# Output projection of the second token block by contraction tile over all columns, with one adaLN gate's first half summed ahead of the attention scores

### Which function is being tuned?

```python
mod = jax.nn.silu(c) @ w_ada + b_ada                 # 2048 x 12288
sh1, sc1, gt1, sh2, sc2, gt2 = split(mod, 6)
u1 = layer_norm(x) * (1 + sc1) + sh1
xl, gl, q, k, v, qi, ki, wi = split(u1 @ w_in)
y_lru = rglru_group(xl, gl, ...)                     # 256 x 1024
y_att = dsa_group(q, k, v, qi, ki, wi, ...)          # 256 x 1024
mix = concatenate([y_lru, y_att], -1) @ w_out        # 2048 x 2048
x = layer_norm(ALPHA * x + (1 + gt1) * mix) * ln1_g + ln1_b
u2 = layer_norm(x) * (1 + sc2) + sh2
# PEER: 8 heads, each picks 16 of 16384 experts for each token
s = einsum(u2 @ w_pq, sub_keys);  eidx, g = product_key_top16(s)
act = gelu(einsum('thkd,td->thk', u_tab[eidx], u2))
y_ffn = einsum('thk,thkd->td', g * act, v_tab[eidx])
x = layer_norm(ALPHA * x + (1 + gt2) * y_ffn) * ln2_g + ln2_b
```

### What does the change do?

Four things change together. The w_out pieces of block 1 become 16 pieces of one contraction tile by all 2048 columns (a partition's part of a piece is one stretch of 8 KB) in the place of 16 pieces of four contraction tiles by 512 columns (four stretches of 2 KB); TensorE keeps all four column groups open in two PSUM pairs, and the four `residual(1, cc)` can all start only after the last piece. The sums of w_ada pair 10 are put on VectorE ahead of the attention scores, and pair 11 takes pair 10's old position; its eight loads are all issued on the sync queue ahead of the first w_out piece. TensorE totals pair 11 ahead of gate 1's broadcast, and no total stands inside block 0's projection any more. The w_out pieces of block 0 go through all eight places of the arena, in order, in the place of three for the first nine; the order in which the row slots are used is rotated to match.

```diff
@@ -69,8 +69,8 @@
     SEGMENTS += [("v", _i - LEAD), ("u", _i)]
 SEGMENTS += [("v", _i) for _i in range(HEADS - LEAD, HEADS)]
 
-EARLY_SLOTS = [5, 6, 7, 0, 1]
-SLOT_CYCLE = [6, 7, 0, 1, 5, 2, 3, 4]
+EARLY_SLOTS = [3, 4, 5, 6, 7]
+SLOT_CYCLE = [4, 5, 6, 7, 3, 0, 1, 2]
 ROW_SLOT, _uses = {}, [0] * NGR
 for _kind, _i in SEGMENTS:
     for _k in range(PK):
@@ -116,11 +116,12 @@
 KEPT = (NGR + 3, NGR + 4)
 PLACE = [n % RING for n in range(NFRONT)]
 PIECES += wo_pieces(0, range(4))
-PLACE += [0, 1, 2, 0, 1, 2, 0, 1, 2, 3, 4, 5, 6, 7, 0, 1]
-PIECES += wo_pieces(1, range(1))[0:2] + head_pieces(0, 0) + head_pieces(0, 1) + wo_pieces(1, range(1))[2:4]
-PLACE += [2, 3, 4, 5, 6, 7, 0, 1]
-PIECES += wo_pieces(1, range(1, 4))
-PLACE += [KEPT[0], KEPT[1], 2, 3, 4, KEPT[0], KEPT[1], 2, 3, 4, KEPT[0], KEPT[1]]
+PLACE += list(range(NGR)) * 2
+WIDE = [(("wo", (1, 1)), k, 1, 0, D) for k in range(KT)]
+PIECES += WIDE[0:2] + head_pieces(0, 0) + head_pieces(0, 1) + WIDE[2:4]
+PLACE += [0, 1, 2, 3, 4, 5, 6, 7]
+PIECES += WIDE[4:KT]
+PLACE += [KEPT[0], KEPT[1], 0, 1, 2, KEPT[0], KEPT[1], 0, 1, 2, KEPT[0], KEPT[1]]
 NARENA = len(PIECES)
 PIECES += [(("pq", c), 4 * q, 4, c * CW, CW) for c in range(1, 4) for q in range(4)]
 PIECES += head_pieces(1, 0) + head_pieces(1, 1)
@@ -174,17 +175,17 @@
 JOBS += [("ada", 6, "dve"), ("q", 0, "act"), ("ada", 7, "dve"), ("q", 1, "act"), ("k", 0, "act"), ("ada", 8, "dve")]
 JOBS += [("k", 1, "act"), ("ada", 9, "dve"), ("v", 0, "act")]
 JOBS += [("qt", 0, "act"), ("qt", 1, "act"), ("kt", 0, "act"), ("kt", 1, "act")]
-JOBS += [("at", 0, "dve"), ("at", 1, "dve"), ("at", 2, "dve"), ("v", 1, "act")]
+JOBS += [("at", 0, "dve"), ("at", 1, "dve"), ("at", 2, "dve"), ("ada", 10, "dve"), ("v", 1, "act")]
 JOBS += [("pt", 0, "act"), ("pt", 1, "act"), ("pv", 0, "act"), ("pt", 2, "act"), ("pv", 1, "act"), ("pv", 2, "act")]
-JOBS += [("ada", 10, "dve"), ("bc", (GT1, 0), "act"), ("bc", (GT1, 1), "act"), ("wo", (0, 0), "dve"), ("ada", 11, "dve")]
+JOBS += [("ada", 11, "dve"), ("bc", (GT1, 0), "act"), ("bc", (GT1, 1), "act"), ("wo", (0, 0), "dve")]
 JOBS += [("wo", (0, 1), "dve"), ("wo", (0, 2), "dve"), ("wo", (0, 3), "dve")]
 NSPREAD = len(JOBS)
 JOBS += [("bc", (SC2, 0), "act"), ("bc", (SC2, 1), "act"), ("bc", (SH2, 0), "act"), ("bc", (SH2, 1), "act")]
 JOBS += [("skt", "first", "act"), ("ut", 0, "act"), ("ut", 1, "dve")]
 for _h in range(2):
     JOBS += [("pqh", (0, _h), "act"), ("sch", (0, _h), "act")]
-SPREAD_PAIR = [0, 1, 2, 0, 1, 2, 0, 1, 2, 0, 1, 3, 2, 0, 1, 2, 3, 0, 1, 2, 3]
-JOBS += [("wo", (1, 0), "dve"), ("wo", (1, 1), "dve"), ("wo", (1, 2), "dve"), ("wo", (1, 3), "dve")]
+SPREAD_PAIR = [0, 1, 0, 1, 0, 1, 0, 1, 0, 1, 0, 2, 3, 0, 1, 2, 3, 2, 3]
+JOBS += [("wo", (1, 0), "dve"), ("wo", (1, 1), "dve")]
 JOBS += [("skt", 0, "act"), ("skt", 1, "act"), ("ut", 2, "act"), ("ut", 3, "act"), ("pq", 1, "act"), ("sc", 1, "act")]
 NROTATE = len(JOBS)
 JOBS += [("pq", 2, "act"), ("sc", 2, "act"), ("pq", 3, "act"), ("sc", 3, "act")]
@@ -480,9 +481,7 @@
             for n, ((kind, _), k0, nk, col, width) in enumerate(PIECES):
                 w, c0 = SRC[kind]
                 if n == NFRONT:
-                    load_last_gate(range(0, ARING))
-                elif n == NFRONT + RING:
-                    load_last_gate(range(ARING, PAIR_PIECES))
+                    load_last_gate(range(PAIR_PIECES))
                 if n == len(EARLY) * 3:
                     await_ada_used(sp_, ADA_FIRST[LAST_SHIFT])
                 if BEFORE[n] is not None:
@@ -490,7 +489,7 @@
                 elif PLACE[n] < RING:
                     await_ada_used(sp_, ADA_LAST_IN[PLACE[n]])
                 elif PLACE[n] == NGR:
-                    await_job(sp_, ("wo", (1, 3)))
+                    await_job(sp_, ("wo", (1, 1)))
                 elif PLACE[n] in KEPT:
                     await_job(sp_, ("pv", 2))
                 elif PLACE[n] > NGR:
@@ -1155,6 +1154,7 @@
             await_taken(dve, ("k", 1))
             rope(T_Q, 2 * NH, HD, RA, 0).then_inc(qk_roped, 1)
             ada_out(9)
+            ada_sums(10)
 
             def attention_scores(u):
                 b, h0, n, keys = UNITS[u]
@@ -1179,20 +1179,27 @@
 
             for u in range(len(UNITS)):
                 attention_scores(u)
-            ada_sums(10, range(0, 2))
+            ada_out(10)
+            ada_sums(11, range(0, 2))
             for u in range(len(UNITS)):
                 probabilities(u)
-            ada_sums(10, range(2, PAIR_PIECES))
-            ada_sums(11)
-            ada_out(10)
+            ada_sums(11, range(2, PAIR_PIECES))
+            ada_out(11)
 
 
             def residual(b, cc):
-                await_job(dve, ("wo", (b, cc)))
+
+                name = ("wo", (0, cc)) if b == 0 else ("wo", (1, cc // 2))
+                at = 0 if b == 0 else cc % 2 * CW
+                await_job(dve, name)
                 sl = slice(cc * CW, (cc + 1) * CW)
                 tmp = sm[:, b, 0:CW]
-                free(v.tensor_tensor(tmp, bank(("wo", (b, cc)))[:, 0:CW], bc[BC_GT1][:, sl], ALU.mult))
-                await_taken(dve, ("wo", (b, cc)))
+                ins = v.tensor_tensor(tmp, bank(name)[:, at:at + CW], bc[BC_GT1][:, sl], ALU.mult)
+                if b == 0 or cc % 2 == 1:
+                    free(ins)
+                    await_taken(dve, name)
+                else:
+                    steps.seq(ins)
                 steps.seq(v.scalar_tensor_tensor(out=xres[:, b, sl], in0=xres[:, b, sl], scalar=ALPHA, in1=tmp,
                                                  op0=ALU.mult, op1=ALU.add))
                 steps.mark(v.bn_stats(st2[:, b, cc, :], xres[:, b, sl]))
@@ -1328,9 +1335,7 @@
                     dve.sem_inc(slot_free[slot], 1)
 
             await_taken(dve, ("bc", (GT1, 1)))
-            residual(0, 0)
-            ada_out(11)
-            for cc in range(1, 4):
+            for cc in range(4):
                 residual(0, cc)
             dve.wait_ge(ln1_landed, 32)
             mixed_norms(0)
@@ -1429,6 +1434,21 @@
                                     stop=(k == KT - 1))
                 return step
 
+            def mix_wide(tiles):
+
+                for k in tiles:
+                    n = PIECES_OF["wo", (1, 1)][k]
+                    pe.wait_ge(piece_landed[PLACE[n]], 16 * LANDING[n])
+                    for j in range(4):
+                        name = ("wo", (1, j // 2))
+                        out_ = start_job(name) if k == 0 and j % 2 == 0 else bank(name)
+                        last = t.matmul(out_[:, j % 2 * CW:(j % 2 + 1) * CW], concatT[:, k, P:2 * P],
+                                        piece_place(n)[:, 0, j * CW:(j + 1) * CW], start=(k == 0), stop=(k == KT - 1))
+                        if k == KT - 1 and j % 2 == 1:
+                            last.then_inc(psum_full, 1)
+                    if k < KT - 1:
+                        last.then_inc(pieces_used, 1)
+
             def head_step(b):
 
                 def step(out_, k, w):
@@ -1581,6 +1601,7 @@
                     last = t.matmul(out_[:, j * keys:(j + 1) * keys], qT[:, h0 + j, b * P:(b + 1) * P],
                                     kT[:, h0 + j, 0:keys], start=True, stop=True)
                 last.then_inc(psum_full, 1)
+            ada_total(10)
             stream(("v", 1), token_step(uT))
 
             def turn(u):
@@ -1683,31 +1704,26 @@
                 t.matmul(value_sum(b)[:, 0:P], ones[:, :], zeros[:, 0:P], start=False, stop=True,
                          skip_group_check=True).then_inc(y_ready, 1)
 
-            ada_total(10)
+            ada_total(11)
             broadcast(GT1)
             pe.wait_ge(lru_done, 1)
             await_taken(pe, ("pv", 2))
-            stream(("wo", (0, 0)), mix_step(0))
-            ada_total(11)
-            for c in range(1, 4):
+            for c in range(4):
                 stream(("wo", (0, c)), mix_step(0))
             broadcast(SC2)
             broadcast(SH2)
             pe.wait_ge(subkeys_landed, 16)
             transposes(("skt", "first"), [keyscore[:, 0, j * P:(j + 1) * P] for j in range(4)])
-            stream(("wo", (1, 0)), mix_step(1), (0,))
+            mix_wide(range(0, 1))
             turn_z2(0)
-            stream(("wo", (1, 0)), mix_step(1), (1,))
+            mix_wide(range(1, 2))
             await_taken(pe, ("ut", 0))
             await_taken(pe, ("ut", 1))
             stream(("pqh", (0, 0)), head_step(0))
             head_scores(0, 0)
             stream(("pqh", (0, 1)), head_step(0))
             head_scores(0, 1)
-            stream(("wo", (1, 0)), mix_step(1), (2, 3))
-            stream(("wo", (1, 1)), mix_step(1))
-            stream(("wo", (1, 2)), mix_step(1))
-            stream(("wo", (1, 3)), mix_step(1))
+            mix_wide(range(2, KT))
             for i in range(2):
                 transposes(("skt", i), [keyscore[:, 0, (4 + 6 * i + j) * P:(5 + 6 * i + j) * P] for j in range(6)])
             turn_z2(1)
```

### What did one profiled run look like?

How to read it: one execution, slowest core, us unless ns; L and a number is a source line. 1 busy time by engine, 2 the same in 40 slices (tenths; PEclk the granted TensorE clock), 3 DMA queues, 4 the chain that set the end, 5 groups by cost and what they waited for, 6 DMA issues and landing times.

```text
span 1970.7 us, 12003 instructions
## 1 busy us (share of the span) xinstructions
PE 1396.1 (71%) x4176; PEld 737.2 (37%) x4176; DVE 1309.9 (66%) x1778; ACT 224.4 (11%) x464; POOL 935.3 (47%) x640
## 2 busy tenths in 40 slices
PE   6999999997995499797394662845727438266285
PEld 1558864454462266463252221312313213122132
DVE  5678897256277665565758568587795765957746
ACT  1011140021020120101011010010110101101010
POOL 2111011003013246674757667577675775766741
PEclk9999999998997699999797876968869778687698
DMA  9999799759979889999999999999999999999995
GB/s 379 388 359 390 282 380 348 283 184 349 341 269 414 324 333 415 416 417 411 417 421 422 421 421 422 421 422 421 421 418 423 422 421 416 415 422 421 422 422 220
DMA packets 163596, 754.46 MB, mean 383 GB/s; under 512 B 14113, under 2 KB 24529, under 8 KB 97233
## 3 DMA queue, kind: packets, MB, share of 16 engines
q0 software_dynamic: 97664, 629.18, 77.9%
q1 hardware_dynamic: 59936, 117.45, 16.6%
q10 hardware_dynamic: 5936, 7.07, 1.0%
HBM read 751.56 MB, written 2.10 MB: 382 GB/s over the span
## 4 chain that ended last, share of the span: by engine, by line
PE 50%; DMA 25%; POOL 14%; DVE 6%; issue 4%; ACT 1%; SPq 0%; DVEq 0%; ACTq 0%; POOLq 0%
PE ps L1674 27%; POOL arena L575 14%; DMA arena<-in_peer_u_dram,eidx 9%; PE ps L1420 8%; DMA arena<-in_peer_v_dram,eidx 8%; PE ps L1444 7%; PE ps L1428 4%; DMA tokbuf<-in_w_out_dram 3%; DVE arena L939 2%; DMA arena<-in_w_ada_dram 2%; DMA arena<-in_w_in_dram 2%; DMA arena<-in_w_out_dram 1%; PE ps L1474 1%; PE ps L1390 1%; PE ps L1436 1%
## 5 line engine op out<-in xcount | busy, mean ns | idle before, releaser
L1674 PE MATMUL ps<-arena,sm 128*128 128x512 f32 x1488 | 682.6, 619 | 453.4 <-ACT sm L805 421.1
L1301 DVE SCALAR_TENSOR_TENSOR arena<-arena,tokbuf 128x2048 f32<-128x2048 f32 x256 | 585.6, 2291 | 195.9 <-DMA arena<-in_peer_u_dram,eidx 195.7
L575 POOL DMA_INDIRECT arena<-in_peer_u_dram,eidx x256 | 435.8, 1702 | 379.9 <-PE ps L1674 150.6
L1674 PEld LDWEIGHTS ps<-arena,sm 128*128 128x128 f32 x1488 | 292.2, 199 | 841.2 <-ACT sm L805 437.0
L575 POOL DMA_INDIRECT arena<-in_peer_v_dram,eidx x256 | 415.0, 1621 | 235.9 <-PE ps L1674 172.6
L1325 DVE SCALAR_TENSOR_TENSOR lru<-arena,hk,lru 128x2048 f32<-128x2048 f32 x70 | 164.6, 2352 | 212.8 <-DMA arena<-in_peer_v_dram,eidx 212.5
L939 DVE SCALAR_TENSOR_TENSOR arena<-arena,sT 128x1024 f32<-128x1024 f32 (+1 forms) x195 | 226.1, 1160 | 48.5 <-DMA arena<-in_w_ada_dram 42.7
L520 POOL DMA_DIRECT2D arena<-in_w_ada_dram x88 | 63.5, 724 | 372.1 <-DVE arena L939 330.7
L1420 PE MATMUL ps<-arena,uT 128*128 128x512 f32 x512 | 224.8, 598 | 3.3 <-DMA arena<-in_w_in_dram 2.5
L805 ACT ACTIVATE sm<-ident,hk 128x128 f32<-128x128 f32 x186 | 64.1, 393 | 821.5 <-DVE hk L1314 667.7
L1420 PEld LDWEIGHTS ps<-arena,uT 128*128 128x128 f32 x512 | 97.3, 192 | 125.3 <-issue 117.1
(11 more groups left out here) (224 smaller groups left out, 840.2 us busy)
## 6 DMA issues: line engine op xcount, KB each, us to landing
arena<-in_w_ada_dram POOLq DMA_DIRECT2D x88, 1024.0 KB, 11.1
arena<-in_w_in_dram SPq DMA_DIRECT2D x48, 1024.0 KB, 10.8
arena<-in_w_out_dram SPq DMA_DIRECT2D x26, 1024.0 KB, 13.8
lru<-in_w_pq_dram SPq DMA_DIRECT2D x10, 1024.0 KB, 16.3
arena<-in_w_ada_dram SPq DMA_DIRECT2D x8, 1024.0 KB, 11.9
tokbuf<-in_w_out_dram SPq DMA_DIRECT2D x6, 1024.0 KB, 17.6
concatT<-in_w_pq_dram SPq DMA_DIRECT2D x6, 1024.0 KB, 18.4
arena<-in_w_pq_dram SPq DMA_DIRECT2D x4, 1024.0 KB, 13.9
```

Source lines behind the costliest of these rows:

```text
L575: g.indirect_dma_start(out=gathered[:, slot, :], out_offset=None, in_=u_rows if kind == "u" else v_rows, in_offset=bass.IndirectOffsetOnAx ...
L1301: v.scalar_tensor_tensor(out=gathered[:, slot, :], in0=gathered[:, slot, :], scalar=1.0, in1=u2[:, b, :], op0=ALU.mult, op1=ALU.mult, accu ...
L1674: last = t.matmul(y[:, j * 512:(j + 1) * 512], diag[:, n % NDIAG // 4, n % 4, :], gathered[:, slot, j * 512:(j + 1) * 512], start=False, s ...
```

### How long did it take before?

| what | value |
|---|---|
| median of 3 runs | 1974.05 us (1969.97 to 1976.27) |
| the profiled execution's own time | 1972.55 us |
| its span in the profile | 1970.7 us |
| busy: PE / DVE / ACT / POOL | 71% / 66% / 11% / 47% |
| DMA | 754.46 MB, mean 383 GB/s |
| chain that ended last | PE 50%, DMA 25%, POOL 14%, DVE 6%, issue 4% |

### What was predicted before the run?

The prediction took the DMA engines as full from 740 us on, so only idle DMA time ahead of that counts: 15 us from block 0's projection plus 9 us from block 1's, 24 us, gives 1950 us, range 1934 to 1965.

### What happened to the run time?

Change in run time: -0.67%.

| | before | after |
|---|---|---|
| median of 6 runs | 1975.16 us (1969.97 to 1979.97) | 1961.40 us (1957.18 to 1963.98) |
| ratio | | 0.9933, 95% interval 0.9918 to 0.9949 |
| the profiled execution's own time | 1972.55 us | 1961.83 us |
| its span | 1970.7 us | 1960.0 us |
| chain that ended last, PE / DMA / POOL / DVE | 50 / 25 / 14 / 6% | 48 / 23 / 14 / 9% |

The account below looks back on a forecast made before the run.

Parts of the forecast that it names:

- the full DMA stage: From 740 us on the DMA engines are full, so the end moves by DMA time idle ahead of that.
- Second place: Block 1's projection, after which unit 2's route and the first value rows can start: 9 us to gain.
- a fairer share: Block 1's pieces in 8 KB stretches, as long as a gathered row's: projection ends with the first unit's dots.
- a danger: Gathers beside block 1's pieces: wide pieces take their share from the row gathers, so unit 0's dots come late.
- the 14.6 us of idle DMA time: Two 20 us windows where DMA engines idle 40% and 33%; 9 us of it counted as gain.
- One reading behind it: Last pieces of block 1 crawl beside the gathers: 65.79 us on the chain for two.
- First place: Block 0's projection, after which gathering can start: gathers start about 15 us earlier.
- removed 21 us: Block 0's projection: without waits, lower clock and the total in the middle, 128 matmuls take 55 us, not 76.
- took back 6: Ahead of gate 1's broadcast: pair 11's total now stands there and may come late, costing 6 of 21 us.
- The step that failed: VectorE idles 31.20 us before the attention scores: summing pair 10 there is free and brings pair 11's loads earlier.
- The other side: Slowed gathers, late dots and block 1 residuals, pair 11 delaying probabilities, value rows opening later: 1985 us; slower 0.05.

### Why the forecast had the direction right and the gain too large

**The main cause of the outcome.** The kernel became 13 us faster mainly because w_out pieces of block 1, loaded in stretches of 8 KB per partition and no longer of 2 KB, get as large a share of the DMA engines as the gathered expert rows beside them. With the wide pieces alone the kernel took 1963.86 us against 1972.93 of the kernel before on the same chip (ratio 0.9951); with everything else of the change but narrow pieces 1969.01 (0.9981); with the whole change, but the wide pieces loaded in stretches of 2 KB, 1977.96 (1.0028).

**What sets the end.** The forecast named two places ahead of the full DMA stage: block 0's projection, whose end lets the gathers start (15 us to gain), and block 1's, which lets the value rows start (9 us), 24 us in all and 1950 us for the kernel, with 1934 to 1965 as its range. The measured 1961 us lies near the upper end of that range because one of the two terms was far too large. The forecast took the gather stage as a DMA-bound block that only moves. That held. In all six traces (before, after and four variants) the time from the first value-row matmul to the end is the same, while that matmul moves by 35 us:

| kernel | gathers start | dots of unit 0 done | wait for block 1's product | first value-row matmul | from there to the end |
|---|---|---|---|---|---|
| before | 574.4 | 631.0 | 17.0 | 725.7 | 1245.0 |
| after the change | 571.0 | 637.3 | 0 | 714.6 | 1245.4 |
| wide pieces alone | 571.1 | 637.2 | 0 | 715.4 | 1245.3 |
| all but the wide pieces | 572.4 | 629.4 | 16.6 | 723.4 | 1245.2 |
| change, stretches of 2 KB | 573.2 | 629.2 | 27.6 | 734.2 | 1245.1 |
| change, pair 11 loaded by GpSimd | 555.2 | 621.0 | 0 | 699.0 | 1245.7 |

(us; the last column is the span less the one before it.) The first value-row matmul comes 77.3 to 78.2 us after the dots plus the wait. So all the kernels are told by three terms: the start, the dots, the wait.

**Second place: right, and nearly of the size forecast (9 us; the traces show 7.7, and 7.0 with the wide pieces alone).** The forecast said that stretches of 8 KB would get a fairer share, so that the projection of block 1 would end with the first unit's dots. It ended 51 us after the gathers' start (before: 86), ahead of the dots, and VectorE's wait of 17.0 us went. What came back was in the forecast only as a danger: the gathers give up what the pieces gain. A row took 4.97 us in the place of 3.2, and the dots of unit 0 were done 66.3 us after the start in the place of 56.6. 17.0 less 9.7 leaves 7.3; the rest up to 7.7 lies within the 1 us by which the stretch behind the dots varies. So counting 9 of the 14.6 us of idle DMA time, and not all, was near. One reading behind it was off in size: the 65.79 us that the chain before shows for the last two pieces were mostly the wait for the pieces ahead of them in the queue; one piece took 11.6 to 12.1 us.

**First place: mis-sized, 15 us forecast and 3.4 measured.** (With everything of the change but the wide pieces the kernel became 3.9 us faster.) The forecast removed 21 us from block 0's projection and took back 6 because the total of pair 11 now stands ahead of gate 1's broadcast. The first number was right: the projection took 76.0 us before (459.4 to 535.3) and 55.1 after. The second was not: the projection began 19.1 us later (478.5 against 459.4), so its end moved by 1.7 us only; another 1.7 us came between it and the start of the gathers. That second part is a matter of the clock: from 545 to 555 us TensorE's granted clock was 1.00, against 0.83 before, and its transposes and the eight matmuls behind them took 1.97 and 3.60 us in the place of 2.55 and 4.74. The kernel with the wide pieces alone, whose first place is as before, had this part as well, so it is not shown to come from the first place. The step that failed is that summing pair 10 early, in VectorE's idle time, would let pair 11's loads come early too. They did not depend on places alone. The sync queue of the kernel after, its issues in order of time:

```profile
329.95 100.70 SPq L500 DMA_DIRECT2D arena<-in_w_in_dram  x13
430.70 24.11 SPq L478 DMA_DIRECT2D arena<-in_w_ada_dram  x8
454.86 58.51 SPq L500 DMA_DIRECT2D arena<-in_w_out_dram  x18
```

The last w_in piece stands ahead of pair 11 in that queue, and it waits until TensorE frees a place of the three-place ring, at 430.3 us. VectorE had summed pair 10 by 410 us; its places then stood empty for 20 us, and from 420 to 440 us the DMA engines were 44% busy. Pair 11's first piece was summed at 438.06 us, where before pair 10's had been summed at 422.50 with no wait, as it had landed long since. The delay went through the probabilities and the six other pieces of pair 11 to TensorE. The chain of waits of the kernel after shows it (start, us, what):

```profile
430.29 0.37 SPq L500
...
431.25 9.24 DMA arena<-in_w_ada_dram
...
451.62 2.81 DVE arena L938
...
469.68 3.54 PE ps L1395 x16
473.22 5.44 PE ps L1641 x8
```

Four sums took 2.81 us each in the place of 1.30, just while GpSimd built gate 1's diagonals (451.0 to 461.8 us). That lies on the path, but it is no part of the difference: the chain of the kernel before holds five sums of 2.81 us at the same work. New was the lower clock: after its wait TensorE's granted clock was 0.66 from 460 to 480 us, and the total took 3.54 us and the broadcast 5.58, against 1.84 and 3.68 before. With pair 11's loads on the GpSimd queue, behind pair 10's, the first of them went out at 398.1 us and not at 430.7; the projection began at 462.7 us, the gathers at 555.2, and the kernel took 1948.29 us. That is the 1950 us of the forecast, but by a kernel that was not the one forecast: there the gathers start 19.2 us sooner than before.

**Of the 19.1 us by which block 0's projection began later, 5.4 us lay ahead of all this.** TensorE finished the stream of v's second half at 450.7 us in the place of 445.3. 1.8 us of that is the total of pair 10, now ahead of it. 3.3 us had come up by 195 us, in instructions that the change doesn't touch, part of it at a granted clock of 0.97 between 100 and 150 us where the trace before shows 1.00. The three variants with the same front part show lags of 3 to 7 us there too, the one with the wide pieces alone 0.5 us; where the 3.3 us come from is not shown. The other 13.7 us are the queue's: with pair 11's loads on the GpSimd queue the projection began 3.3 us later than before, and 3.4 us of lag were there already at the end of v's stream.

**The other side.** Forecast as the way to slower, at 1985 us, were gathers slowed by the pieces, residuals that come all at once, and late probabilities. All three were there: the dots 9.7 us later, the four residuals of block 1 together from 637.3 us on, the probabilities at 443.6 us in the place of 427.3. None made the kernel slower, as the first was paid for by the wait that it removed, the second found VectorE with no wait for the product left, and the third had slack up to the end of v's stream. With the pieces in stretches of 2 KB the residuals' part became real: 1977.96 us.

### What carries over to other kernels?

Where weight loads ran beside gathers here, the share that each stream got went with the length of its contiguous stretches (2 and 8 KB were measured, beside rows of 8 KB). In such a place cut a late, urgent piece so that a partition's part is one long stretch, even at the price of results that all come at the end, and count what the other stream loses. When a consumer is moved forward, look for the queue that issues its loads and for what stands ahead of them in it; a free buffer is no use while the queue waits for another one. Look for the event after which the rest of the kernel is a fixed length (here the first value-row matmul, 1245 us from the end) and price changes by what moves it.

### What did the runs show of the hardware?

**Shares on the DMA engines.** Two streams ran side by side, gathered rows with stretches of 8 KB and weight pieces of 1 MB. With stretches of 8 KB in the pieces, each stream moved 1 MB in 4.97 us; with 2 KB, 1 MB of rows took 3.17 us and 1 MB of pieces 12.63, a ratio of 4.0, as that of the stretches. The sum stayed nearly the same, 422 and 414 GB/s from 600 to 620 us. The Trainium skill ("DMA: Bandwidth & Descriptors", section "Queues, rings and completion order") says that an engine goes in turn between the queues it has work for, each time for one packet of several descriptors. By that rule, with equal numbers of descriptors in a turn, the shares go as the descriptors' sizes; the traces agree, at 1.0 and 4.0, though none of them shows the turns themselves.

**VectorE beside GpSimd.** A scalar-tensor-tensor of 128x1024 float32 with both tensors in SBUF took 1.30 us alone and 2.81 us while GpSimd ran its tensor-tensor operations. The Trainium skill ("GPSIMD Engine Reference", section "Specifications") says that GpSimd shares its SBUF interfaces with VectorE and contends with VectorE's instructions that have two SBUF inputs; the trace agrees, with a factor of 2.2.
